# Four moves in a two-block transformer kernel: splits among the squares, the short feed-forward part first, an input loaded earlier, a division one job later

**Trace summary.** The page is one execution under the profiler, slowest core; times in us unless marked ns, Lnnn a source line. Parts: engine busy times, 40 slices in busy tenths (PEclk is TensorE's granted clock), DMA queues, the critical chain, the costliest instruction groups (busy, mean ns, idle before and its releaser), DMA issues.

```text
span 4046.0 us, 66982 instructions
## 1 busy us (share of the span) xinstructions
PE 3886.3 (96%) x28202; PEld 3645.7 (90%) x28202; DVE 2491.1 (62%) x4328; ACT 1870.9 (46%) x2717; POOL 651.0 (16%) x474
## 2 busy tenths in 40 slices
PE   7999999999999899997999999999999999999998
PEld 6877889999999888887999999999999888888878
DVE  4465566666666666766555567777545455555566
ACT  3333355445444555555444445555444344444454
POOL 1000010000000300000000138888810000000011
PEclk8999999999999899998999999999999999999999
DMA  5523346666666444444665668888876677777754
GB/s 168 165 87 127 103 142 218 209 217 218 212 195 186 136 145 141 125 142 130 184 187 184 187 179 194 206 204 199 213 236 204 201 230 240 229 239 230 239 161 136
DMA packets 266348, 743.46 MB, mean 184 GB/s; under 512 B 60413, under 2 KB 87453, under 8 KB 265918
## 3 DMA queue, kind: packets, MB, share of 16 engines
q1 hardware_dynamic: 215358, 688.69, 54.6%
q0 software_dynamic: 50688, 50.49, 6.0%
HBM read 703.23 MB, written 35.83 MB: 183 GB/s over the span
## 4 chain that ended last, share of the span: by engine, by line
PE 89%; DVE 4%; ACT 4%; issue 1%; DMA 1%; POOL 1%; SPq 0%; DVEq 0%; ACTq 0%; POOLq 0%
PE ps L1255 64%; PE ps L1439 18%; PE ps L1264 2%; DVE spl L1809 2%; PE ps L1364 2%; ACT sph L1532 1%; PE ps L1392 1%; PE ps L1374 1%; POOL total L2174 0%; DVE t L1820 0%; ACT hcat L1543 0%; DVE t L2070 0%; DMA raw<-in_w_in 0%; ACT L1637 0%; DMA raw<-in_w_kdup 0%
## 5 line engine op out<-in xcount | busy, mean ns | idle before, releaser
L1255 PE MATMUL ps<-hcat,sph 128*128 128x256 f32 x11840 | 2174.9, 287 | 55.7 <-DVE spl L1809 13.1
L1532 ACT ACTIVATE sph<-raw 128x1024 fp32r<-128x1024 f32 (+1 forms) x1292 | 1331.2, 1033 | 1625.8 <-PE ps L1255 1170.6
L1809 DVE TENSOR_TENSOR spl<-raw,sph 128x1024 fp32r<-128x1024 f32 (+1 forms) x1292 | 1550.7, 1202 | 737.6 <-ACT sph L1532 734.7
L1255 PEld LDWEIGHTS ps<-hcat,sph 128*128 128x128 f32 x11840 | 1867.4, 194 | 75.4 <-issue 36.5
L1255 PE MATMUL ps<-hcat,spl 128*128 128x256 f32 x5920 | 1688.3, 285 | 0.0
L1255 PEld LDWEIGHTS ps<-hcat,spl 128*128 128x128 f32 x5920 | 1148.4, 194 | 0.0
L1439 PE MATMUL ps<-sph,t 128*128 128x512 f32 x2048 | 646.6, 397 | 9.5 <-DVE t L2145 9.5
L1255 PE MATMUL ps<-t,sph 128*128 128x256 f32 x3488 | 630.1, 283 | 16.0 <-DVE t L1746 10.8
L1255 PEld LDWEIGHTS ps<-t,sph 128*128 128x128 f32 x3488 | 541.1, 190 | 21.0 <-DVE t L1746 11.7
L2197 POOL DMA_INDIRECT gates_scratch<-t x256 | 477.4, 1865 | 124.1 <-issue 75.3
L1255 PE MATMUL ps<-t,spl 128*128 128x256 f32 x1744 | 493.6, 283 | 0.0
(11 more groups left out here) (244 smaller groups left out, 2262.4 us busy)
## 6 DMA issues: line engine op xcount, KB each, us to landing
raw<-in_u_dense SPq DMA_DIRECT2D x256, 512.0 KB, 4.7
raw<-in_peer_v SPq DMA_DIRECT2D x256, 512.0 KB, 4.6
raw<-in_w_up SPq DMA_DIRECT2D x176, 512.0 KB, 4.5
raw<-in_w_down SPq DMA_DIRECT2D x80, 512.0 KB, 4.3
raw<-in_w_in SPq DMA_DIRECT2D x52, 512.0 KB, 4.3
gates_scratch<-t POOLq DMA_DIRECT2D x32, 512.0 KB, 3.2
raw<-in_w_xr SPq DMA_DIRECT2D x32, 512.0 KB, 3.8
raw<-in_w_yr SPq DMA_DIRECT2D x32, 512.0 KB, 3.8
```

Of the source, the lines that this page charges most:

```text
L1255: ins = e.matmul(o, lhsT=a[c][:, j * 128:(j + 1) * 128], rhs=L["x"][d][:, n, :], start=k0 + j + c + d == 0, stop=k0 + j == last and c == 1)
L1532: e.activation(spl_ap[p["spl"]][0][:, 0:p["n"]], raw_ap[p["raw"]][:, 0:p["n"]], ACT.Copy).then_inc(*A.up(("hi", s[1])))
L1809: e.tensor_tensor(l[:, 0:p["n"]], raw_ap[p["raw"]][:, 0:p["n"]], h[:, 0:p["n"]].bitcast(fp32), ALU.subtract).then_inc(*V.up(("lo", s[1])))
```

**Timings so far.**

| | before |
|---|---|
| median of 3 runs | 4053.97 us (4049.72 to 4054.42) |
| profiled execution | 4047.91 us, span 4046.0 us |
| TensorE matmul busy | 3886.3 us (96%) |
| VectorE busy | 2491.1 us (62%) |
| ScalarE busy | 1870.9 us (46%) |
| GpSimd busy | 651.0 us (16%) |
| DMA | 743.46 MB, mean 184 GB/s |
| chain that ended last | PE 89%, DVE 4%, ACT 4%, issue 1%, DMA 1%, POOL 1% |

**Task.**

```python
def rmsnorm(x, g):
    x32 = x.astype(jnp.float32)
    y = x32 * lax.rsqrt(jnp.mean(x32 * x32, axis=-1, keepdims=True) + EPS)
    return (y * g.astype(jnp.float32)).astype(x.dtype)
...
        x = x + jnp.concatenate([o_a, o_b, o_c], axis=-1) @ w_out[l]
        h = rmsnorm(x, norm_mlp[l])
        x = x + conv_ffn(h, w_up[l], conv_w[l], conv_b[l], w_down[l])
    return rmsnorm(x, norm_final)
...
        h = h + (g_attn * y_attn + g_rnn * y_rnn) @ w_out[l]
        h = h + peer_ffn(rms_norm(h, ffn_norm[l]), w_peer_q[l], peer_subkeys[l], peer_u[l], peer_v[l])
        gate = jax.nn.sigmoid(rms_norm(h, ple_norm[l]) @ w_ple_gate[l])
        h = h + gate * (p[l] @ w_ple_proj[l])
    return rms_norm(h, final_norm)
```

**Patch.**

- At the start the last low half of the norm is issued ahead of the squares, and two weight pieces are split after four and after eight squares; before, part of the squares stood between the high halves, and the two splits behind all of them.
- The feed-forward part has 44 blocks of 128, done in six parts: before 8, 8, 8, 8, 8, 4; after 4, 8, 8, 8, 8, 8.
- The embedding's input is loaded and halved right after the sub-keys, at the start of the expert stage; before, at its switch to the expert values.
- The reciprocal of the softmax's sum and the scaling of the probabilities become a step of their own, "shares", issued behind the next job's scores; the second attention stage's lag goes from 1 job to 2.

```diff
--- before.py
+++ after.py
@@ -380,12 +380,12 @@
             raised(N1, k, xt[k])
         if c < 2:
             step("early", c, c)
-        for k in range(4 * c - 4, 4 * c):
-            if c:
-                squared(N1, k, xt[k])
-    for k in range(12, 16):
-        squared(N1, k, xt[k])
-    step("early", 3, 3)
+    low(N1)
+    for c in range(4):
+        for k in range(4 * c, 4 * c + 4):
+            squared(N1, k, xt[k])
+        if c < 2:
+            step("early", 3, 2 + c)
     ht = scale(N1, 4)["keys"]
     tq, tk, tv = [None] * 12, [None] * 12, {}
 
@@ -490,7 +490,7 @@
     def weave(jobs, front, back, fillers, lag=2):
         todo = [list(f) + [0, None][len(f) - 2:] for f in fillers]
         rounds, total = len(jobs) + lag + 1, sum(f[1] for f in todo)
-        now = [None]
+        now, behind = [None], []
 
         def advance(n, most, due):
             while most > 0 and (todo or now[0]):
@@ -511,10 +511,14 @@
                 back(jobs[n - lag - 1])
             if lag <= n < len(jobs) + lag:
                 transposed(jobs[n - lag])
+            if 0 < n <= len(jobs):
+                behind.append(jobs[n - 1])
             if n < len(jobs):
                 while any(f[3] is not None and f[3] <= n for f in todo + [now[0]] * (now[0] is not None)):
                     advance(n, 1, True)
                 front(jobs[n])
+            while behind:
+                step("shares", behind.pop(0))
             left = sum(f[1] for f in todo) + (now[0][1] if now[0] else 0)
             advance(n, left - total * (rounds - 1 - n) // rounds, False)
         while todo or now[0]:
@@ -583,7 +587,7 @@
         todo.append((to_k(D["w_in"], 22 + j, j, room), 2))
         if j % 2:
             todo.append((to_v(3 + j // 2, 128 * (j - 1), room), 4))
-    weave(jobs, front, back, todo, 1)
+    weave(jobs, front, back, todo, 2)
 
     step("mark", "h_read")
     h_free = [("P", "h_read"), ("V", "h_read")]
@@ -658,27 +662,25 @@
                 step("clear", n, zero, ("ff", n))
         later(1, joined)
 
-    def down(c, f, keys, N=None):
+    def down(c, first, f, keys, N=None):
         m = len(keys)
         flush()
         for n in range(16):
-            go(residual([D["w_down"][n, :, c * COLS:c * COLS + m * 128]], f.ap, keys, n))
+            go(residual([D["w_down"][n, :, 128 * first:128 * (first + m)]], f.ap, keys, n))
             if N and n:
                 prepare(N, n - 1, xt[n - 1])
         step("mark", f"down{c}")
         f.free = [("P", f"down{c}")]
 
-    before = None
+    before, first = None, 0
     for c in range(6):
         f, keys = FF.next(), []
-        ffree = list(f.free)
-        for k in range(8 if c < 5 else 4):
-            if k == 0:
-                ffree = list(f.free)
-            up(8 * c + k, f, k, keys, ffree)
+        ffree, m = list(f.free), 4 if c == 0 else 8
+        for k in range(m):
+            up(first + k, f, k, keys, ffree)
             if k == 1 and before:
                 down(*before)
-        before = (c, f, keys)
+        before, first = (c, first, f, keys), first + m
     flush()
     step("mark", "ups")
     N4 = prenorm("gfa", XT, 16, H, [("P", "ups")], twice=("norm_final", RT, [("V", "ups")]))
@@ -923,6 +925,7 @@
     hsm = al(8)
     ppT = [al(S) for _ in range(2)]
     step("load_sk")
+    step("load_pp")
     tpq = [None] * 16
 
     def to_pq(n):
@@ -995,11 +998,9 @@
 
     go(to_pq(0))
     go(to_pq(1))
-    together([(to_pq(n), 2) for n in range(2, 16)] + [(scores_of(e), 2) for e in range(128)], heads_in(), 0.6)
-    step("load_pp")
     for k in range(2):
         step("halves", ("pp", k), PQ, k, ppT[k], [("pp_in",)])
-
+    together([(to_pq(n), 2) for n in range(2, 16)] + [(scores_of(e), 2) for e in range(128)], heads_in(), 0.6)
     GA = Ring([Slot([work[:, 2048 * i + 1024 * j:2048 * i + 1024 * j + 1024].rearrange("p (g t) -> p g t", t=S)
                      for j in range(2)], i) for i in range(3)])
     for b in GA.slots:
@@ -1964,12 +1965,16 @@
                 q.wait_ge(*V.now())
                 if len(parts) == 1:
                     e.tensor_scalar(c[:, 3:4], c[:, 0:1], -scale, None, ALU.mult).then_inc(*V.up(("mx", id_)))
-                    q.wait_ge(*done(("e", id_, 0)))
-                    e.reciprocal(c[:, 7:8], c[:, 4:5]).then_inc(*V.up())
                 else:
                     e.tensor_reduce(c[:, 3:4], c[:, 0:len(parts)], AX, ALU.max, negate=True
                                     ).then_inc(*V.up(("mx", id_)))
-                    q.wait_ge(*done(("e", id_, len(parts) - 1)))
+            elif k == "shares":
+                job = s[1]
+                parts, c, id_, nk = job["parts"], job["c"].ap, job["id"], (job["i"] + 1) * 128
+                q.wait_ge(*done(("e", id_, len(parts) - 1)))
+                if len(parts) == 1:
+                    e.reciprocal(c[:, 7:8], c[:, 4:5]).then_inc(*V.up())
+                else:
                     e.tensor_reduce(c[:, 7:8], c[:, 4:4 + len(parts)], AX, ALU.add).then_inc(*V.up())
                     q.wait_ge(*V.now())
                     e.reciprocal(c[:, 7:8], c[:, 7:8]).then_inc(*V.up())
```

**Estimate beforehand.** The prediction took TensorE, busy for 96% of the span, to bound the kernel, so only its idle stretches could be won back. Its terms, 7 + 8 + 7 + 2 = 24 us off 4054, gave 4030 us, 8 times in 10 between 4018 and 4044.

**Outcome.** New time over old: 0.9932, so faster.

The kernel after takes 4025.47 us (median of 4 runs, 4022.01 to 4026.43) against 4053.24 us before (4049.72 to 4054.42): a ratio of 0.9932, with a 95% interval of 0.992 to 0.9944. That is 27.8 us less, or 23 to 32 us by the interval. The profiled execution after takes 4026.43 us, its span is 4024.6 us; the two spans differ by 21.4 us.

The account below looks back on a forecast made before the run.

Parts of the forecast that it names:

- Feed-forward, forecast 8 us: Last down pass: eight blocks per tile let GpSimd keep up, tail about 4 us, last gated block wanted later; 8 us.
- Embedding's input, forecast 7 us: Before the expert values: loading early cuts TensorE's 9.55 us wait to about 2.5 us; 7 us won.
- Start, forecast 7 us: Kernel start: low half issued ahead of the squares comes some 12 us earlier; net gain 7 us after later split waits.
- a little: Kernel start: a small, unsized loss to a lower clock after the new gaps, within the net 7 us.
- Softmax, forecast 2 us: Softmax division: VectorE no longer stands on ScalarE's exponential, which may shorten the 19.6 us before the recurrent gates; 2 us.
- The forecast way to a slower kernel: Both attention stages: later probabilities delay transposes, half a microsecond in each of 80 jobs, 40 us, to 4070; slower 0.04.

**Why the prediction was right, and where its terms were off.**

The forecast was 4030 us (4018 to 4044), 24 us less; measured were 4025.47 us, 27.8 us less. The main cause: two idle stretches of TensorE, the norm's end behind the last down pass and the switch to the expert values, became shorter, and with them went some (feed-forward) or all (values) of the time at the lower clock that followed. With the feed-forward order alone the kernel took 4039.14 us, 11.3 us less, and its feed-forward stretch fell from 781.4 to 770.7 us; with the embedding's input alone it took 4040.54 us, 12.6 us less, and its values' stretch fell from 728.4 to 719.3 us. That is 10.7 + 9.1 = 19.8 us by the traces. That the sum came within 4 us is partly luck: these two terms were 4.8 us too small together, the softmax's was 2 us too large, and the start's may have been right or 5 us too large.

- **Feed-forward, forecast 8 us: the mechanism held, the size was too small.** The forecast was that a tile of four blocks is too short for GpSimd's two additions of squares. They took 1.14 and 0.92 us on the mean, 2.06 us per tile of the result, without idle time, and TensorE's tiles started 2.03 us apart; with eight blocks per tile, 2.82 us apart, GpSimd stood idle 1.05 us per tile. When TensorE ended its last tile, ten of GpSimd's 30 additions were still to come before (the first of them just starting), five after. But VectorE was just as full, with 2.2 us of work per tile, and TensorE's short waits in the pass were for VectorE's split; no run took the squares off GpSimd, so that GpSimd alone set this pace is not shown. With the short part third instead of last the stretch is 770.78 us, as with it first (770.78), so the last place is what cost. The waits gave 5.5 us (norm), 1.0 (gated block) and 1.3 (short waits for splits), 7.8 us together; the forecast had 8 for them. What it left out is the clock, 2.7 us. That the wait left for the norm is 5.1 us and not 4 is a small miss the other way.
- **Embedding's input, forecast 7 us: the wait was right, the clock was left out.** The wait fell from 9.55 to 2.28 us, 7.3 us. Before, the idle stretch was followed by 5 us at a granted clock of 0.50; after, the clock stayed at 1.00, which gave 2.4 us more (1.3 to 2.7 us against the other traces with the input at its old place). The Trainium skill (TensorE: Matmul & The Clock Gate, Terms) puts the cost of a throttled stretch at about its length times one less the ratio. By that an estimate for those 5 us is 2.5 us, and the trace agrees with its 2.4.
- **Start, forecast 7 us: not settled.** 5.8 us are won at the third projection (35.8 against 41.6 us, means of two and six traces). At the first up projection the means are 617.2 and 618.9 us, 1.7 us. The low half of the normed input did come 12 us earlier. The forecast allowed "a little" for a lower clock; in the trace of the kernel after, stretches at the lower clock took back most: the first 43 us behind the third projection's start ran at a granted clock of 0.92, where before it was 1.00. But with the start alone the timed runs were 8.1 us faster (4 to 12), and without it the whole change was 2.9 us slower by the medians. The part helps; whether by 2 or by 8 us stays open.
- **Softmax, forecast 2 us: none found.** The step that failed is that taking VectorE off the exponential shortens the wait of the recurrent gates: their 19.6 us stayed at 19.5. At the longest of them VectorE had stood 1.72 us on the exponential; after, it stands 2.28 us on the high half of a weight piece, which ScalarE makes behind that same exponential, and the wait is 7.54 us where it was 7.56. A score wait of 2.3 us was exchanged for one of 3.0 us at a transpose. With this part alone the kernel took 4048.92 us, and the interval of its ratio holds 1. The forecast way to a slower kernel, half a microsecond in each of 80 jobs, did not occur: one wait of 3.0 us is the only new one.

Between the two profiled executions, the start gives 1.7 us, feed-forward 10.5 and the values 9.7; the stretch between the latter two and the end of the kernel took 0.4 and 0.2 us longer, so that the spans differ by 21.4 us. The other 6 us of the timed difference lie in no trace: the profiled execution of before, 4047.91 us, was 5.3 us under the median of its timed runs, and that of the kernel after, 4026.43 us, 1.0 us over its own.

**What to carry to other kernels.**

When a norm's squares ride along with a matmul pass, compare the time per tile of the adding engine, and of the engine that splits the weights, with the pass's time per tile, and give that pass the longest tiles. An input that depends on nothing belongs at a place where its engines are not waited for, since each engine runs its list in order and everything behind it waits too. A stand that is taken off one engine helps only if its next step does not hang on the same thing. Price an idle stretch of TensorE as the wait plus the slower stretch behind it (here 9.55 us of idle time had one, 2.28 us had none), and price a change of two or three microseconds only over several executions.

**What the runs showed of the hardware.**

VectorE's subtraction is slower beside GpSimd's additions. In the last down pass of the kernel before, from 1357 to 1377 us, where GpSimd adds squares (busy us, mean ns of one, idle us):

```profile
L1809 DVE TENSOR_TENSOR spl<-raw,sph 128x512 fp32r<-128x512 f32 x10 | 11.7, 1172 | 0.0
L2174 POOL TENSOR_TENSOR total<-total,sqs 128x256 f32<-128x256 f32 x10 | 11.4, 1137 | 232.7 <-ACT sqs L1557 232.7
L2174 POOL TENSOR_TENSOR rt<-rt,sqs 128x256 f32<-128x256 f32 x10 | 9.2, 921 | 0.0
```

After, the 128x512 subtractions stand in the first down pass, where GpSimd adds nothing:

```profile
L1810 DVE TENSOR_TENSOR spl<-raw,sph 128x512 fp32r<-128x512 f32 x4 | 2.8, 688 | 1.6 <-ACT sph L1533 1.6
```

The same subtraction takes 1172 ns beside GpSimd's additions and 688 ns without them; in the last down pass before, too, it took 0.69 us just ahead of GpSimd's first addition (at 1356.34 us) and 1.22 us just behind it (at 1358.03). The Trainium skill (SBUF — State Buffer, Who interferes with whom) says that a VectorE instruction with two inputs in SBUF contends with a GpSimd instruction that reads SBUF; these rows agree. VectorE's addition of a result out of PSUM, which has one input in SBUF, took 412 ns beside the same additions and 420 ns in the first down pass after, so it was not slowed.

Executions also differ by stretches at the lower clock where the program is the same: the end of the kernel behind the expert values, edited in no kernel and with the same waits of TensorE within 0.2 us, took 134.78 us at a mean granted clock of 0.95 and 139.28 us at 0.92.
